# Weight slabs of 1 MB stored and loaded as two contiguous halves

## The edit

In HBM each slab is laid out as two blocks, [2, 128, 1024], the first holding columns 0 to 1023 of every partition and the second the rest, each contiguous. Every whole slab is loaded by two transfers, one for each half, into the same buffer and with the same semaphore, and ScalarE's wait counts 32 for it in place of 16. The pieces of slabs 0 and 1 are the same pieces as before, read from the new places. The on-chip layout and all arithmetic are unchanged.

```diff
             def load_head(i):
                 c = slice(i * PIECE, (i + 1) * PIECE)
-                sp.dma_start(raw[:, 0, c], weights[0][:, c]).then_inc(head_loaded[i], 16)
+                at = slice(i % 2 * PIECE, (i % 2 + 1) * PIECE)
+                sp.dma_start(raw[:, 0, c], weights[0][i // 2][:, at]).then_inc(head_loaded[i], 16)
...
             for half, signal in enumerate((second_loaded, loaded[1])):
                 c = slice(half * SLAB // 2, (half + 1) * SLAB // 2)
-                sp.dma_start(raw[:, 1, c], weights[1][:, c]).then_inc(signal, 16)
+                sp.dma_start(raw[:, 1, c], weights[1][half]).then_inc(signal, 16)
             for n in range(2, N_SLABS):
                 if n >= RAW:
 
                     sp.wait_ge(lo_ready, n - RAW + 1)
-                sp.dma_start(raw[:, n % RAW, :], weights[n]).then_inc(loaded[n % RAW], 16)
+                for half in range(2):
+                    c = slice(half * SLAB // 2, (half + 1) * SLAB // 2)
+                    sp.dma_start(raw[:, n % RAW, c], weights[n][half]).then_inc(loaded[n % RAW], 16)
...
+            def landings(n):
+
+                return 32 * (n // RAW) + (32 if n % RAW > 1 else 16 if n % RAW else 0)
+
             def split_to(last):
 
                 for n in range(done[0], min(last + 1, N_SLABS)):
 
-                    act.wait_ge(loaded[n % RAW], 16 * (n // RAW + (1 if n % RAW else 0)))
+                    act.wait_ge(loaded[n % RAW], landings(n))
...
-    weights = np.concatenate(stream, 0)
+    weights = np.concatenate(stream, 0).reshape(-1, P, 2, SLAB // 2).transpose(0, 2, 1, 3)
```

## The program it belongs to

```python
def swiglu(x, w_gate, w_up, w_down):
    return (jax.nn.silu(x @ w_gate) * (x @ w_up)) @ w_down
...
    for i in range(DEPTH):
        ff1 = swiglu(x, ffn_w_gate[i, 0], ffn_w_up[i, 0], ffn_w_down[i, 0])
        x = layer_norm(ALPHA * x + 0.5 * ff1, ln_g[i, 0], ln_b[i, 0])
        j = i // 2
        if i % 2 == 0:
            h = x @ ab_w_in[j]
            ...
            att = sliding_window_sink_attention(q, k, v, ab_sinks[j])
            sgu = chunked_sgu(su, sv, sgu_ln_g[j], sgu_ln_b[j], sgu_w_s[j], sgu_b_s[j])
            mix = jnp.concatenate([att, sgu], axis=-1) @ ab_w_out[j]
        else:
            mix = short_conv_mixer(x, sc_w_in[j], sc_conv_w[j], sc_w_out[j])
        x = layer_norm(ALPHA * x + mix, ln_g[i, 1], ln_b[i, 1])
        ff2 = swiglu(x, ffn_w_gate[i, 1], ffn_w_up[i, 1], ffn_w_down[i, 1])
        x = layer_norm(ALPHA * x + 0.5 * ff2, ln_g[i, 2], ln_b[i, 2])
        x = x + (p[i] @ ple_w_proj[i]) * jax.nn.sigmoid(x @ ple_w_gate[i])
```

## Where the time went without the edit

| what | before |
|---|---|
| time, median of 3 runs | 633.68 us (632.84 to 634.3) |
| span of the profiled execution, slowest core | 626.7 us (all cores 623.7 to 626.7) |
| PE busy | 593.5 us, 95% |
| DVE busy | 493.2 us, 79% |
| ACT busy | 416.0 us, 66% |
| DMA, queue of SyncE | 179.59 MB, 84.6% of 16 engines |
| weights, 167 whole slabs | 1024 KB each, 14.7 us from issue to landing (median) |
| chain that ended last | PE 78%, DVE 10%, DMA 5%, ACT 4% |

### Profiler output for the unedited kernel

How to read it: one execution, slowest core, us unless ns; L and a number is a source line. 1 busy time by engine, 2 the same in 40 slices (tenths; PEclk the granted TensorE clock), 3 DMA queues, 4 the chain that set the end, 5 groups by cost and what they waited for, 6 DMA issues and landing times.

```text
span 626.7 us, 7920 instructions; the slowest of 8 cores (623.7 to 626.7 us)
## 1 busy us (share of the span) xinstructions
PE 593.5 (95%) x3120; PEld 419.4 (67%) x3120; DVE 493.2 (79%) x523; ACT 416.0 (66%) x468; POOL 7.2 (1%) x14
## 2 busy tenths in 40 slices
PE   3999999999999979999999899999999899999777
PEld 2999999877668747565656455565765575556454
DVE  3578776744478878988988889888699989889785
ACT  4765665743358767777776777787676777777763
POOL 1001000000000010000000000000000000000000
PEclk9999999999999999999999999999999999999999
DMA  8999986685436536999999999999999999999960
GB/s 223 331 295 324 325 313 211 232 282 177 179 130 206 198 134 239 322 333 338 341 347 335 324 335 352 343 342 326 334 344 340 342 342 324 334 345 348 342 243 18
DMA packets 27973, 180.09 MB, mean 287 GB/s; under 512 B 4893, under 2 KB 5215, under 8 KB 6561
## 3 DMA queue, kind: packets, MB, share of 16 engines
q1 hardware_dynamic: 27937, 179.59, 84.6%
HBM read 179.31 MB, written 0.26 MB: 287 GB/s over the span
## 4 chain that ended last, share of the span: by engine, by line
PE 78%; DVE 10%; DMA 5%; ACT 4%; issue 1%; SPq 1%; DVEq 0%; ACTq 0%
PE bank L1031 20%; PE bank L1033 20%; PE bank L1032 20%; PE bank L1171 9%; DVE w_lo L649 6%; DMA raw<-weights 5%; PE bank L1173 4%; PE bank L1203 2%; ACT w_hi L375 2%; PE bank L1117 2%; PE bank L1066 1%; SPq L303 1%; PE bank L1242 0%; ACT L380 0%; DVE stats_M L760 0%
## 5 line engine op out<-in xcount | busy, mean ns | idle before, releaser
L649 DVE TENSOR_TENSOR w_lo<-raw,w_hi 128x2048 fp32r<-128x2048 f32 x167 | 378.3, 2290 | 67.9 <-ACT w_hi L375 67.7
L375 ACT ACTIVATE w_hi<-raw 128x2048 fp32r<-128x2048 f32 x167 | 314.0, 1910 | 52.8 <-PE bank L1033 34.9
L1031 PE MATMUL bank<-w_hi,x_parts 128*66 128x512 f32 (+3 forms) x392 | 153.5, 392 | 1.7 <-DVE w_lo L649 0.7
L1032 PE MATMUL bank<-w_lo,x_parts 128*66 128x512 f32 (+3 forms) x392 | 152.7, 390 | 0.0
L1033 PE MATMUL bank<-w_hi,x_parts 128*66 128x512 f32 (+3 forms) x392 | 152.7, 390 | 0.0
L1171 PE MATMUL bank<-x_parts,w_hi 128*128 128x388 f32 x352 | 106.8, 373 | 11.6 <-DVE w_lo L654 10.7
L1173 PE MATMUL bank<-x_parts,w_lo 128*128 128x194 f32 x352 | 90.7, 258 | 0.0
L1031 PE MATMUL bank<-w_hi,o_hi 128*66 128x512 f32 (+1 forms) x192 | 76.1, 396 | 3.0 <-DVE o_lo L654 2.3
L1031 PEld LDWEIGHTS bank<-w_hi,x_parts 128*66 128x66 f32 (+1 forms) x392 | 54.6, 139 | 35.8 <-DVE w_lo L649 2.6
L1033 PEld LDWEIGHTS bank<-w_hi,x_parts 128*66 128x66 f32 (+1 forms) x392 | 54.2, 138 | 34.9
L1171 PEld LDWEIGHTS bank<-x_parts,w_hi 128*128 128x128 f32 x352 | 68.1, 194 | 13.0 <-issue 9.4
(11 more groups left out here) (158 smaller groups left out, 395.6 us busy)
## 6 DMA issues: line engine op xcount, KB each, us to landing
raw<-weights SPq DMA_DIRECT2D x167, 1024.0 KB, 14.7
raw<-weights SPq DMA_DIRECT2D x4, 256.0 KB, 8.4
raw<-weights SPq DMA_DIRECT2D x2, 512.0 KB, 9.0
x<-xT SPq DMA_DIRECT2D x2, 388.0 KB, 6.2
sgu_gain<-sgu_gb SPq DMA_DIRECT2D x1, 512.0 KB
spatial_E<-sgu_wT SPq DMA_DIRECT2D x1, 264.0 KB
outT<-x SPq DMA_DIRECT2D x2, 128.0 KB, 2.0
spatial_M<-sgu_wT SPq DMA_DIRECT2D x1, 136.1 KB
```

The source lines that it names most:

```text
L375: nc.scalar.activation(w_hi[:, n % RING, :], raw[:, n % RAW, :], ACT.Copy).then_inc(hi_ready, 1)
L649: nc.vector.tensor_tensor(w_lo[:, s, :], raw[:, n % RAW, :], w_hi[:, s, :].bitcast(F32), ALU.subtract).then_inc(lo_ready, 1)
L1031: nc.tensor.matmul(out, a_hi, w_hi[:, slot, c], start=start, stop=False)
L1032: nc.tensor.matmul(out, a_hi, w_lo[:, slot, c], start=False, stop=False)
```

## A guess before measuring

The prediction took the weight stream from 250 to 600 us as the bound. Rows were put at almost nothing and one more completion per slab at 1 to 2 us, giving 634.8 us, range 628 to 644 us.

## Measured

Run time went up by 1.5%.

The changed kernel took 645.43 us at the median of its runs, against 634.3 us for the kernel before in the same set. The ratio of the two is 1.0147, with a 95% interval of 1.0115 to 1.018: slower, by less than 2%. The ratio leaves out one much slower run of each kernel (690.68 and 683.72 us); of the other four of the changed kernel two took 640.19 and 641.01 us, and two, with some cores at a granted TensorE clock of 0.95, took 645.43 and 647.16 us. Run once more, later and beside other kernels on one chip, the same changed kernel took 636.54 us against 631.63 us: ratio 1.0083, interval 1.007 to 1.0095. The loss that repeats is thus nearer 1% than 1.5%.

The account below looks back on a forecast made before the run.

Parts of the forecast that it names:

- What bounds the kernel: From 250 to 600 us the weight stream bounds; a 1% change in rate moves the end by up to 3.5 us.
- What the rows cost: In the weight stream, 16 engines move rows of 4 KB about as fast as 8 KB; row size costs almost nothing.
- How the row was misread: Evidence from the start, 8 to 12 us: 566 packets with a mean of 2.5 KB moved 349 GB/s at 98% share.
- What the second transfer costs: One more completion per slab and engine, 10 to 20 ns of 3.08 us; over 113 slabs 1 to 2 us.
- The direction: Whole kernel: a small loss likeliest; slower by over 0.2% had a chance of 0.42, faster by over 0.2% 0.30.
- The issue time: On the weight queue, the doubled issues of 0.33 us stay far below the 3.08 us of a slab.
- The number: Time of the whole kernel: likeliest 634.8 us, range 628 to 644 us.

## Afterwards

### Why the prediction had the direction and missed the size

**What bounds the kernel: right.** The forecast was that from 250 to 600 us the weight stream sets the pace, so that each 1% of rate moves the end by up to 3.5 us and a slower rate is paid in full. In the first pair of traces a slab of 1 MB took 3.102 us before and 3.213 us after, 112 ns more. Over 113 slabs that is 12.6 us, and the span grew by 12.5 us, from 626.7 to 639.2 us. That the two agree so closely is partly luck, as the profiled execution of before was faster than any timed one. The cleaner pair comes from one chip: with one transfer per slab, rows of 2 KB in place of 4 KB took 146 ns more per slab, 16.5 us over 113 slabs, and the time rose by 20.4 us, from 637.2 to 657.59. Part of the rest was lost earlier: by 250 us a core had loaded 58.9 MB with rows of 2 KB and 59.6 MB with rows of 4 KB. Where the DMA engines had room, from 125 to 200 us, the rate stayed (192 and 193 GB/s) and TensorE stayed full. ScalarE's waits for weights after 250 us rose from 14.7 to 48.7 us.

The time counts only the slowest core, and that hid a part of the cost. When the change was run again on one chip, the mean span of the cores rose by 6.9 us (626.7 to 633.6), but that of the slowest core by 5.2 us (629.7 to 634.9), because the cores of the changed kernel end closer together: within 2.2 us, against 5.4 us before. Why they do was not looked for.

**What the rows cost: wrong, and this is the step that failed.** The forecast said that the size of the rows would cost almost nothing, because packets with a mean of 2.5 KB had moved 349 GB/s between 8 and 12 us. The rows were the main cause of the measured loss. With one transfer per slab in every case, rows of 8, 4 and 2 KB gave 3.102 (from the first set of runs), 3.179 and 3.325 us per slab, about 9 ns for each further packet of an engine. Rows of 4 KB in one transfer, without the second transfer, took 637.2 us against 631.74 us, 0.9% more, and 637.3 us against 631.63 us when run again; the change itself took 636.54 us beside that. Eight more packets per slab and engine at 9 to 10 ns are 72 to 78 ns, that is 8 to 9 us over 113 slabs; the mean span rose by 7.1 us and the time by 5.5 us. The Trainium skill, DMA: Bandwidth & Descriptors, section "Why small descriptors are slow (HBM only)", names a fixed overhead for each packet in the DMA engine; the growth over the three row sizes agrees in kind. The example that the Trainium skill gives there is a descriptor of 256 bytes; the runs here show a cost at 4 KB too, though not that it is the same overhead.

**How the row was misread.** The stretch of 4 us was too short, and it was picked. The 4 us ahead of it had 112 GB/s; both together moved 1.84 MB in 8 us, 230 GB/s. In the same 4 us, 8 to 12, the eight cores ranged from 333 to 412 GB/s. Even in the steady part, with 8 KB rows alone, seven stretches of 4 us on core 3 gave between 317 and 367 GB/s. A cost of 9 ns on a packet of 4 KB, which takes some 200 ns (3.18 us for 16), is under 5% and can't be seen in such a window. A long stretch with the engines at a share of 1.00 is needed, with one row size alone, and the trace of before has none for smaller rows. Of the seven, these two had the lowest and the highest rate:

```profile
250.00:254.00 4.00, 4.00 (x21) 2.39 (x20) 3.97 (x2) 2.44 (x4) 0.00 (x0) 1.00 1.00 317
...
550.00:554.00 4.00, 4.00 (x19) 2.35 (x18) 3.34 (x4) 2.87 (x2) 0.00 (x0) 1.00 1.06 367
```

**What the second transfer costs: small, as forecast.** The forecast put one more completion at 10 to 20 ns per slab, 1 to 2 us in all, an estimate that it worked out from no row. Beside one transfer of the same rows on the same chip, the second cost 7 ns per slab (3.183 against 3.176 us), and the times did not differ beyond their intervals (ratios 1.0083 and 1.0092). This term alone made up the whole 1.1 us that was forecast.

**The direction: right by luck.** The loss was forecast for the second transfer, which cost nothing that the times show; it came from the rows, which the forecast had put at almost nothing.

**The issue time: harmless, as forecast, but not unchanged.** The median issue of a weight transfer on SyncE's queue went from 328 to 568 ns, with a longest of 4.8 us. The DMA engines still had a share of 1.00. With one transfer of the same rows the median was 368 ns, and the kernel was no faster (637.3 against 636.54 us).

**The place in HBM: not considered.** It works the other way. Column halves loaded from the old layout, in which each transfer skips every other 4 KB, took 647.96 us, a ratio of 1.0263; from the contiguous halves the ratio is 1.0083 on that chip. So the new layout is not what costs: a split by columns without it costs more.

**The number.** 634.8 us was forecast, 1.1 us over 633.68; the ratio of 1.0147 means some 643 us. That is near the upper end of the forecast range, 644 us, but no term of the forecast leads there. Part of the gap is not a property of the change. The same kernel run later gave 1.0083, or 639 us on that base, and in the first set two runs with some cores at a granted clock of 0.95 took 645 and 647 us, where two others took 640 and 641 us. Why a slab took 3.213 us in the first profile and 3.183 us in the later one was not settled.

### What to carry to other kernels

Where the profile shows DMA at a share of 1.00 and its landings lag by several buffers, count data packets per engine as a cost: here about 9 ns each with rows of 2 to 8 KB, against nothing where the share was 0.55. Keep the longest contiguous row in HBM: with a slab loaded by one transfer into 8 KB of each partition, a break on the HBM side alone doubled the packets and cost 0.9%. If a tile must be split into column pieces, store the pieces contiguously (0.8% lost here, against 2.6%). Do not split a 128-partition load by partitions (at least 15% slower here). Compare kernels on one chip and in one set of runs before charging a few tens of nanoseconds to a mechanism. And when only the slowest core is timed, look at the spans of all: a change in how evenly they end can hide part of a cost.

### What the runs showed that was not expected

- Two transfers of 64 partitions per slab, with the same 8 KB rows, made the kernel take 729 to 791 us against 632. In the traced execution, the slowest of four, seven cores ran at 227 to 233 GB/s with the DMA engines shown as busy throughout, against 338 GB/s for one transfer of 128 partitions. The Trainium skill, DMA: Bandwidth & Descriptors, section "Rules for kernel authors", advises against two transfers to disjoint partition halves, since they share the same engines and "serialize". The measurement agrees with the advice and shows more than serialising: from 250 to 600 us the mean of the eight cores fell from 118.3 to 83.2 MB, by 30%. Why is open.
- A transfer's issue can hold SyncE's queue. The median was 328 ns for one transfer of 8 KB rows, 368 ns for one of 4 KB rows, 568 ns for each of two of 4 KB rows and 2.76 us for one of 2 KB rows, while SyncE's waits for VectorE to free a buffer fell from 491.8 to 288.4 us with the change. What holds an issue is not shown. The issuing instructions of the kernel before, of the one with one transfer of 4 KB rows, of the 2 KB kernel and of the changed one, from the rows of the `raw` tile (min, median and max in ns, first and last start in us):

```profile
L320 SPq DMA_DIRECT2D raw<-weights x167: 327/328/2440, 6.8 to 588.4; - x167
```

```profile
L321 SPq DMA_DIRECT2D raw<-weights x167: 367/368/4392, 4.5 to 596.6; - x167
```

```profile
L321 SPq DMA_DIRECT2D raw<-weights x167: 367/2759/5818, 5.0 to 622.7; - x167
```

```profile
L323 SPq DMA_DIRECT2D raw<-weights x334: 327/568/4837, 4.5 to 601.0; - x167
```

- One tiny transfer of 128 bytes behind each slab cost 0.66% of the time (635.06 against 631.63 us), while loading a slab of 4 KB rows by two transfers of 512 KB in place of one of 1 MB cost nothing measurable (636.54 and 637.3 us).
